# A two-layer hybrid decoder in three-part fp32r products: products paired with up group n+2, border squares and decay columns moved, and low parts of up weights made by VectorE

**Profile.** The page is one execution under the profiler, slowest core; times in us unless marked ns, Lnnn a source line. Parts: engine busy times, 40 slices in busy tenths (PEclk is TensorE's granted clock), DMA queues, the critical chain, the costliest instruction groups (busy, mean ns, idle before and its releaser), DMA issues.

```text
span 1451.1 us, 19640 instructions
## 1 busy us (share of the span) xinstructions
PE 1415.9 (98%) x7628; PEld 1191.6 (82%) x7628; DVE 839.4 (58%) x1316; ACT 678.6 (47%) x1236; POOL 558.7 (39%) x255
## 2 busy tenths in 40 slices
PE   8999999999999999999998989999999999999998
PEld 7988888747889778888887978888988978888886
DVE  5641010264244888888238346688747598777716
ACT  5232232344344644545435267764735554554442
POOL 5245435432453223332355134447536042332342
PEclk9999999999999999999999999999999999999999
DMA  6322232400335233331432133121122443323241
GB/s 243 112 87 87 92 110 87 145 30 7 111 94 197 88 116 116 116 95 51 162 100 69 51 115 117 60 88 60 38 80 81 153 133 99 113 91 116 68 151 58
DMA packets 67524, 144.69 MB, mean 100 GB/s; under 512 B 4080, under 2 KB 4464, under 8 KB 66544
## 3 DMA queue, kind: packets, MB, share of 16 engines
q1 hardware_dynamic: 64976, 134.29, 28.1%
q10 hardware_dynamic: 2464, 9.25, 1.7%
HBM read 137.22 MB, written 6.31 MB: 99 GB/s over the span
## 4 chain that ended last, share of the span: by engine, by line
PE 86%; DVE 5%; ACT 4%; POOL 2%; issue 2%; DMA 0%; DVEq 0%; ACTq 0%
PE bank L535 26%; PE bank L537 25%; PE bank L536 25%; PE bank L750 2%; POOL w_lo L414 1%; PE bank L736 1%; PE bank L927 1%; PE bank L883 1%; PE bank L588 1%; POOL side_lo L414 1%; DVE resid L1930 1%; DVE mix L1902 1%; DVE gk L2303 1%; ACT w_hi L1208 1%; PE bank L768 0%
## 5 line engine op out<-in xcount | busy, mean ns | idle before, releaser
L414 POOL TENSOR_TENSOR w_lo<-w_raw,w_hi 128x1024 fp32r<-128x1024 f32 (+1 forms) x172 | 435.4, 2555 | 755.4 <-ACT w_hi L1542 431.8
L535 PE MATMUL bank<-act_hi,w_hi 128*128 128x512 f32 (+1 forms) x816 | 293.8, 360 | 1.3 <-DVE act_lo L1970 0.6
L536 PE MATMUL bank<-act_lo,w_hi 128*128 128x512 f32 (+1 forms) x816 | 292.4, 358 | 0.0
L537 PE MATMUL bank<-act_hi,w_lo 128*128 128x512 f32 (+1 forms) x816 | 292.2, 358 | 0.0
L535 PEld LDWEIGHTS bank<-act_hi,w_hi 128*128 128x128 f32 x816 | 154.5, 189 | 24.4 <-DVE act_lo L1970 1.1
L537 PEld LDWEIGHTS bank<-act_hi,w_lo 128*128 128x128 f32 x816 | 154.3, 189 | 22.8
L536 PEld LDWEIGHTS bank<-act_lo,w_hi 128*128 128x128 f32 x816 | 154.5, 189 | 22.2
L1208 ACT ACTIVATE w_hi<-w_raw 128x1024 fp32r<-128x1024 f32 x98 | 98.5, 1057 | 150.6 <-PE bank L537 142.7
L1516 ACT ACTIVATE t_hi<-quarter 128x1024 fp32r<-128x1024 f32 x84 | 89.0, 1060 | 129.2 <-PE bank L537 110.6
L535 PE MATMUL bank<-t_hi,fast_hi 128*128 128x512 f32 x336 | 131.7, 392 | 7.1 <-issue 4.9
L537 PE MATMUL bank<-t_hi,fast_lo 128*128 128x512 f32 x336 | 130.9, 389 | 0.0
(11 more groups left out here) (298 smaller groups left out, 2704.3 us busy)
## 6 DMA issues: line engine op xcount, KB each, us to landing
w_raw<-in_mlp_w_up_dram SPq DMA_DIRECT2D x32, 1024.0 KB, 5.4
quarter<-in_mlp_w_down_dram SPq DMA_DIRECT2D x48, 512.0 KB, 4.6
w_raw<-in_ret_w_in_dram SPq DMA_DIRECT2D x22, 1024.0 KB, 5.0
w_raw<-in_gdn_w_in_dram SPq DMA_DIRECT2D x16, 1024.0 KB, 5.3
w_raw<-in_ret_w_out_dram SPq DMA_DIRECT2D x8, 1024.0 KB, 4.9
w_raw<-in_mlp_w_down_dram SPq DMA_DIRECT2D x8, 1024.0 KB, 4.9
kept<-resid SPq DMA_DIRECT2D x2, 2048.0 KB, 7.6
resid<-kept SPq DMA_DIRECT2D x2, 2048.0 KB, 8.1
```

The lines of the kernel that those rows point to most:

```text
L414: done = nc.gpsimd.tensor_tensor(LO[slot][:, kt, :], RAW[raw][:, kt, :], HI[slot][:, kt, :].bitcast(F32), ALU.subtract)
L535: pe.matmul(dst, sta_hi, mov_hi, start=first, stop=False, skip_group_check=adds)
L536: pe.matmul(dst, sta_hi, mov_lo, start=False, stop=False, skip_group_check=adds)
L537: return pe.matmul(dst, sta_lo, mov_hi, start=False, stop=last, skip_group_check=adds)
```

**Starting point.**

- time, median of 3: 1453.7 us (1453.33 to 1455.48)
- profiled execution's own time / its span: 1453.19 us / 1451.1 us
- mean granted TensorE clock: 0.995
- busy: PE, PEld: 1415.9 us (98%), 1191.6 us (82%)
- busy: DVE, ACT, POOL: 839.4, 678.6, 558.7 us
- chain that ended last: PE 86%, DVE 5%, ACT 4%, POOL 2%, issue 2%
- POOL L414 w_lo, 128x1024, x172: 435.4 us, mean 2555 ns
- DVE L2146 t_lo, 128x1024, x84: 113.4 us, mean 1350 ns
- DVE L1902 mix by gains, 128x512, x16: 26.3 us, mean 1654 ns

**Task.**

```python
D_MODEL = 1024; SEQ = 512; DEPTH = 2; D_FF = 4 * D_MODEL

def sq_relu_mlp(h, w_up, w_down):
    return jnp.square(jax.nn.relu(h @ w_up)) @ w_down
...
# gated_deltanet: decay and gate columns, from a small projection
beta = jax.nn.sigmoid(beta_raw.astype(f32))
g = -jnp.exp(a_log.astype(f32)) * jax.nn.softplus(a_raw.astype(f32) + dt_bias.astype(f32))
...
for i in range(DEPTH):
    gains = norm_gains[i]
    hn = rms_norm(h, gains[0])
    mix = retention(hn, ...) if i % 2 == 0 else gated_deltanet(hn, ...)
    h = h + rms_norm(mix, gains[1])
    ff = sq_relu_mlp(rms_norm(h, gains[2]), mlp_w_up[i], mlp_w_down[i])
    h = h + rms_norm(ff, gains[3])
```

**Change tried.** TensorE now runs product s of unit u ahead of up part s of group u+2, for all six units, so neither unit 0's products nor group 7's up parts run alone. ScalarE, VectorE and SyncE follow that order: hidden high and low parts are made a unit earlier, and chunk (2, 0) is loaded and split ahead of the block's first tile. The low parts of the up weights of groups 2 to 7 are made by VectorE (`low_up`), and GpSimd keeps the block's last four chunks (`low_plain`). Three of the four border squares come ahead of the last split on ScalarE, and VectorE multiplies a tile by its gains as soon as the next tile is taken. The decay columns' exponentials and logarithm stand after the first group's last tap on ScalarE, and VectorE makes the columns ahead of the last convolution tile of that group.

```diff
@@ SyncE, stream_mlp
                 for v in range(2):
                     chunk(v, 0)
                     chunk(v, 1)
+                chunk(2, 0)
                 sp.wait_ge(sem("acts_transposed"), TT * (2 * layer + 2))
                 sp.dma_start(kept[layer], resid[:, :, :]).then_inc(sem("resid_kept"), 16)
                 quarters(0)
-                chunk(2, 0)
                 chunk(2, 1)
-                quarters(1)
                 chunk(3, 0)
-                for u in range(1, FAST):
-                    chunk(u + 2, 1)
+                for u in range(FAST):
+                    chunk(u + 3, 1)
                     if u + 1 < FAST:
                         quarters(u + 1)
-                    chunk(u + 3, 0)
+                    chunk(u + 4, 0)
...
-                chunk(PARTS, 1)
-                chunk(PARTS + 1, 0)
                 chunk(PARTS + 1, 1)
@@ GpSimd (before: low_parts over all these chunks)
+            def low_plain(layer):
+                c1 = MLP[layer][1][1]
+                for c in range(c1, c1 + 4):
+                    pool.wait_ge(w_ready, 2 * c)
+                    low_part(c % 2, 2 * c, c % 2)
@@ TensorE, mlp
-                for p in range(7):
-                    product(0, p)
-                for u in range(1, FAST):
+                for u in range(FAST):
                     for s in range(8):
-                        up_part(u + 1, s)
                         if s < 7:
                             product(u, s)
-                for s in range(8):
-                    up_part(PARTS - 1, s)
+                        up_part(u + 2, s)
@@ ScalarE, mlp: the order of the work, cut
+                split(2, 0)
                 take_tile(0, 0)
...
+                for u in range(FAST):
+                    w, v = u + 1, u + 2
+                    take_tile(w, 3)
...
+                    t_high(u, 2)
+                    if u == 0:
+                        take_product(0)
+                    split(v, 1)
...
+                    t_high(u, 3)
...
+                    t_high(u, 5)
...
+                    split(v + 1, 0)
+                    t_high(u, 6)
+                    take_tile(v, 0)
...
+                take_tile(PARTS - 1, 3)
                 split(PARTS, 1)
+                plain_high(PARTS - 1, 3)
                 split(PARTS + 1, 0)
+                half_squares(2 * layer + 2, 0, 3)
                 split(PARTS + 1, 1)
-                half_squares(2 * layer + 2)
+                half_squares(2 * layer + 2, 3)
@@ ScalarE, DeltaNet projections (the same lines stood at the head of group 1)
                         if gi == 0 and m == 3:
+                            act.wait_ge(sem("cols_a"), 1)
+                            act.activation(ct[:, 2:4, :], ct[:, 0:2, :], ACT.Exp).then_inc(sem("cols_b"), 1)
+                            act.wait_ge(sem("rows_landed"), 48)
+                            act.activation(head_rows[:, 2, :], head_rows[:, 1, :], ACT.Exp).then_inc(sem("cols_b"), 1)
+                            act.wait_ge(sem("cols_c"), 1)
+                            act.activation(ct[:, 6, :], ct[:, 5, :], ACT.Ln).then_inc(sem("cols_d"), 1)
                             act.wait_ge(chunk_used, GDN_K[2] + 2)
                             split_one(GDN_K[1] + 4, 0)
@@ VectorE, first_half (gained(m): HALF_EPS and the multiplication of mix by the gains)
-                for m in range(TT):
-                    take_out(b, 0, m, more)
-                for m in range(TT):
+                def gained(m):
...
+                for m in range(TT):
+                    take_out(b, 0, m, more)
+                    if more and m:
+                        gained(m - 1)
+                for m in range(TT - 1 if more else 0, TT):
+                    gained(m)
@@ VectorE, mlp
+                def low_up(v, j):
+                    c = MLP[layer][0][1] + 2 * v + j
+                    if (v, j) == (2, 0):
+                        dve.wait_ge(w_ready, 2 * c)
+                    for half in range(2):
+                        dve.wait_ge(w_high, 2 * c + half + 1)
+                        kt = slice(half * CK // 2, (half + 1) * CK // 2)
+                        dve.tensor_tensor(LO[c % 2][:, kt, :], RAW[c % 2][:, kt, :], HI[c % 2][:, kt, :].bitcast(F32),
+                                          ALU.subtract).then_inc(w_ready, 1)
...
                 combine(0, S3)
                 hid_low(0, A11)
                 hid_low(0, S3)
+                low_up(2, 0)
...
+                for u in range(FAST):
+                    w, v = u + 1, u + 2
...
+                    take_product(u, 1)
+                    low_up(v, 1)
+                    if w < FAST:
+                        hid_low(w, S2)
+                    t_low(u, 3)
...
+                    take_product(u, 4)
                     t_low(u, 6)
+                    if v + 1 < PARTS:
+                        low_up(v + 1, 0)
...
@@ VectorE, DeltaNet projections
-            convolve(0)
+            convolve(0, 0, 3)
             columns_between()
             columns_after()
+            convolve(0, 3)
             convolve(1)
```

More of the change, by code:

```diff
@@ L143, in hybrid_trunk @@
                [16, 18, 20, 22, 24, 26, 28, 30, 48, 50, 52, 54, 56, 58])]
-    PLAIN_AT = [((0, 32), (24, 56)), ((0, 8), (16, 24))]
+    PLAIN_AT = [((0, 32), (24, 56)), ((0, 8), (32, 40))]
     fast_hi = [[[big(f"fast_hi{a}{b}{i}", [P, 2, 2 * P], F32R, HID_AT[a][b][i]) for i in range(7)]
@@ L461, in _ @@
             low_head(1)
-            low_parts(FIRST_CHUNK[1] + 4, FIRST_CHUNK[2])
+            low_plain(0)
             low_side(GDN_K[1], HEAD_SLOTS[2][0])
@@ L527, in _ @@
             low_head(3)
-            low_parts(FIRST_CHUNK[3] + 4, CHUNKS)
+            low_plain(1)
         @block.tensor
@@ L1260, in tail_splits, with half_squares @@
                 split_one(c0 + 4 + 3, TAIL_SLOTS[3])
-            def half_squares(b):
-                for m in range(TT):
+            def half_squares(b, first=0, last=TT):
+                for m in range(first, last):
                     act.wait_ge(emptied, 4 * (NEXT_GROUP[b] - 2) + m + 1)
@@ L1488, in hid_high @@
                         act.wait_ge(bank_full, 4 * (g0 + 2))
-                    if which == A11 and v > 1:
-                        act.wait_ge(sem("prod_full"), 14 * (FAST * layer + v - 1))
+                    if v > 1:
+                        p = [first for _, first, _ in PRODUCTS].index(which)
+                        act.wait_ge(sem("prod_full"), 2 * (7 * (FAST * layer + v - 2) + p + 1))
                     src = s3_made[:, :, :] if which == S3 else cells(relu, which)
@@ L1496, in plain_high @@
                     act.wait_ge(sem("squared"), tiles + TT * v + m + 1)
[L1497 to L1500, removed]
+                    act.wait_ge(sem("prod_full"), 14 * (FAST * layer + FAST - 1))
                     act.activation(plain_hi[layer][v - FAST][:, m, :], relu[:, m, :], ACT.Copy)\
@@ L1556, in mlp @@
                 hid_high(0, A22)
+                hid_high(0, N4)
                 t_high(0, 1)
-                hid_high(0, N4)
                 take_tile(1, 0)
@@ L1561, in mlp @@
                 take_tile(1, 2)
[L1562 to L1580, removed]
-                    t_high(u, 2)
-                    hid_high(u, S1)
-                    hid_high(u, A22)
+                for u in range(FAST):
+                    w, v = u + 1, u + 2
+                    take_tile(w, 3)
+                    if u == 0:
+                        hid_high(w, A11)
+                        hid_high(w, S3)
+                    if w < FAST:
+                        hid_high(w, A12)
+                    else:
+                        plain_high(w, 3)
+                    t_high(u, 2)
+                    if u == 0:
+                        take_product(0)
+                    split(v, 1)
+                    if w < FAST:
+                        hid_high(w, S2)
+                        hid_high(w, S1)
                     t_high(u, 3)
+                    if w < FAST:
+                        hid_high(w, A22)
                     t_high(u, 4)
-                    hid_high(u, N4)
+                    if u == 0:
+                        take_product(2, -1.0)
+                    if w < FAST:
+                        hid_high(w, N4)
+                    t_high(u, 5)
+                    if u == 0:
+                        take_product(3)
                     split(v + 1, 0)
-                    t_high(u, 5)
+                    t_high(u, 6)
                     take_tile(v, 0)
-                    t_high(u, 6)
+                    if u + 1 < FAST:
+                        t_high(u + 1, 0)
+                    else:
+                        act.wait_ge(sem("t_ready"), 7 * FAST * (layer + 1))
+                        load_gains(2 * layer + 2)
                     take_tile(v, 1)
@@ L1594, in mlp @@
                         hid_high(v, S3)
-                        t_high(u + 1, 0)
-                        take_tile(v, 2)
```

(80 more changed lines are left out.)

**Forecast.** The prediction took TensorE to bound the kernel, with only its gaps to win: 7 us at the MLP blocks' starts, 3.5 at the border and 0.8 at the key transposes, 11.3 us to 1442.4 us; it predicted 1442.5 us, range 1438.0 to 1448.0.

**Outcome.** The kernel now needs 1.2% less time.

| | before | after |
|---|---|---|
| time, median | 1454.49 us (4 runs) | 1437.52 us (4 runs, 1436.78 to 1438.55) |
| span of the profiled execution | 1451.1 us | 1434.8 us |
| busy PE, DVE, ACT, POOL | 1415.9, 839.4, 678.6, 558.7 us | 1411.8, 825.8, 676.0, 414.6 us |
| granted clock, mean | 0.995 | 0.998 |

The ratio after to before is 0.9884, with a 95% interval of 0.9867 to 0.9901: 17 us faster. Over all 13 measured executions of the kernel before its median is 1453.68 us, so the difference is nearer to 16.2 us, which is also what the two profiled spans give (16.3 us). The four executions of the changed kernel differ among themselves by 1.8 us, with a mean granted clock of 0.996 or 0.998, and the profiled one is the fastest of them.

What follows compares the result with a forecast made beforehand.

Steps and rivals of the forecast that it cites:

- TensorE bounds, only gaps can be won: Whole kernel: TensorE is busy for all of 70.00 us in an MLP block's steady part; its matmuls stay, gaps are few.
- Both blocks' gaps go: 7 us: Start of both MLP blocks: an up part between products gives VectorE twice the time for each, closing TensorE's gaps, 7 us.
- The added subtractions fit: MLP blocks: four more VectorE subtractions per unit, some 9 us in 70, fit its 11.4 us idle as GpSimd stops slowing it.
- The rival: MLP blocks: VectorE delivers each weight half late, 0.6 us at 24 chunks, costing 14.4 us, to 1456.8 us; slower: chance 0.04.
- 3.5 us at the border, part being eaten by GpSimd's work: Border after first MLP block: moving squares and multiplications forward wins 3.5 us; GpSimd's work on the next weights eats part.
- The decay columns save 0.8 us: First key transposes, a 5.05 us gap: ScalarE's split waits for banks, so earlier decay columns save only 0.8 us.

**Why the prediction was right in kind and short in size.**

The main cause of the measured 16 to 17 us is that TensorE, which bounds the kernel, lost its stops at the head of both MLP blocks: each block takes 244.83 us from its first down product to its first plain product, not 249.8, and two blocks make 9.9 of the 16.3 us by which the span fell. The border behind the first block gives 4.8 us and the DeltaNet key stage 1.6 us, of which 0.9 us is a shorter time at the lower clock that the change isn't shown to have brought.

- **"TensorE bounds, only gaps can be won."** Right. TensorE is busy all of every stretch inside the blocks after the change, and stretches that the change doesn't touch took the same time to within 0.1 us (285.08 and 285.07 us between the key stage and the second block).
- **"Both blocks' gaps go: 7 us."** The direction was right and the term too small; this is the step that failed by most. It took the idle in the busy table, 3.5 us a block, as the loss. The five stops show 3.51 us of idle but kept matmuls from starting for about 4.7 us: a matmul's record lasts 0.39 us while the next may start 0.23 us after it, which hides 0.16 us of every stop, and the start behind it is 0.07 us late. With GpSimd making the low parts in the new order, a single stop of 1.08 us idle came back per block, and the block was 1.36 us longer than in the changed kernel. At the measured 4.9 to 5.0 us per block the forecast's sum would have been 2.9 us larger, 1439.5 us, within the range still.
- **What closes the stops.** The forecast gave it all to the order, with the up part between two products doubling VectorE's time for each. The new order alone, with GpSimd's low parts, brings 3.6 us per block, and VectorE's low parts alone, in the old order, 2.2 us; together 4.9 us. What in the new order does it, the up part in between or the hidden parts made a unit earlier, no run separates. VectorE's additions fell from 1677 to 1222 ns and its hidden low parts from 1053 to 689 ns, while its additions out of a bank stayed (679 and 685 ns). The order isn't the cause of that: in the old order, with only the low parts moved to VectorE, the same groups took 1218, 685 and 681 ns:

```profile
L2159 DVE TENSOR_TENSOR mix<-mix,bank 128x512 f32<-128x512 f32 x152 | 99.1, 679 | 22.4 <-PE bank L537 21.8
L2139 DVE TENSOR_TENSOR quarter<-quarter,quarter 128x1024 f32<-128x1024 f32 x48 | 80.5, 1677 | 0.9
L2111 DVE TENSOR_TENSOR fast_lo<-relu,fast_hi 128x512 fp32r<-128x512 f32 x72 | 75.6, 1053 | 1.4 <-ACT fast_hi L1492 1.4
```
```profile
L2166 DVE TENSOR_TENSOR mix<-mix,bank 128x512 f32<-128x512 f32 x152 | 99.9, 685 | 24.0 <-PE bank L540 23.7
L2146 DVE TENSOR_TENSOR quarter<-quarter,quarter 128x1024 f32<-128x1024 f32 x48 | 58.6, 1222 | 1.2
L2176 DVE TENSOR_TENSOR w_lo<-w_raw,w_hi 128x1024 fp32r<-128x1024 f32 x48 | 56.5, 1220 | 0.0
L2116 DVE TENSOR_TENSOR fast_lo<-relu,fast_hi 128x512 fp32r<-128x512 f32 x72 | 49.4, 689 | 4.4 <-ACT fast_hi L1492 4.4
```
```profile
L2145 DVE TENSOR_TENSOR quarter<-quarter,quarter 128x1024 f32<-128x1024 f32 x48 | 58.5, 1218 | 0.9
```

  (Groups by line, first of the kernel before, then of the one after, then of the old order with VectorE's low parts: busy time, mean ns, idle before.) The Trainium skill, "SBUF — State Buffer", section "Who interferes with whom", says that a VectorE instruction with two SBUF inputs contends with a GpSimd instruction that reads SBUF, and one with at most one SBUF input does not. These rows agree on both: the two-input forms got faster when GpSimd stopped, the form with a bank as one input did not.
- **"The added subtractions fit."** Right: they take 56.5 us in all, 1220 ns each, and VectorE's busy time in the kernel still fell, from 839.4 to 825.8 us, though not through the move alone (see the last part). The rival, that VectorE would deliver weight halves late, doesn't show: no stop of TensorE inside the blocks.
- **"3.5 us at the border, part being eaten by GpSimd's work."** Too small by 1.3 us. The whole 4.18 us wait went and nothing of it was eaten: three of the four multiplications moved ahead of GpSimd's low part and took 0.68 us, not 2.8. The forecast saw the lower clock in the transposes' 1.87 us but put no price on it; they take 1.06 us now. The six matmuls behind them got 0.9 us shorter too, but that went into a wait, of which 0.62 us shows ahead of the second transposes. With the squares and multiplications at the border put back alone, the span grew by 6.5 us: the full wait was back, and so were two stretches at a granted clock of 0.50, longer in all than the one stretch of the kernel before. What the border saves by the clock is thus not a fixed sum.
- **"The decay columns save 0.8 us."** Right in size for the wait, 5.05 to 4.30 us, and in half for the reason given. ScalarE's split, which then waits for TensorE's banks, starts 0.34 us earlier; the other 0.41 us came from VectorE, which was still at the columns when ScalarE had begun the taps. The stretch behind the wait then gave 0.9 us more that no term had. This was chance as far as the traces show: with the columns put back alone 0.26 us of it returned, but with the columns early and only the low parts given back to GpSimd, the same stretch behind the same 4.30 us wait took 13.40 us, nearly the 13.48 us before, as the clock stayed low for 5.1 us and not 3.4 us.

The clock's share of the measured difference is thus about 1.7 us: 0.8 at the first transposes, 0.9 behind the key wait. The Trainium skill, "TensorE: Matmul & The Clock Gate", section "HAM oscillation — how this bites in real kernels", tells of waits behind which TensorE starts again at the lower clock, 1.2 GHz. This case agrees for the waits of 4 to 5 us: behind each the granted clock was 0.50, at the restart or within 0.7 us of it. A wait of 1.97 us was followed by 0.50 in one kernel and by 1.00 in another. With 1.7 us for the clock, 2.9 us for the stops and 0.4 us for the border (0.7 us more of the wait, less 0.3 us lost between the second and third sets of transposes), the forecast's 11.3 us would have been 16.3 us, as in the spans. The terms whose size the forecast had wrong are the stops (7 us, measured 9.9 us), by far the most, and the border (3.5 us, measured 4.8 us). What stays open is why an equal wait keeps the clock low for longer in one kernel than in another.

**What to carry to other kernels.**

Where TensorE is the bound, price a stop by the distance between two matmul starts less the usual one, not by the idle in the table: here 3.5 us of idle in five short stops were 4.7 us of the 4.9 us won. A wait of several microseconds costs its own length and then the time at the lower clock behind it, so it belongs in the sum as two terms, the second with a spread: behind one and the same wait of 4.30 us it differed by 1.1 us between three kernels. So a gain of that size seen in one trace is no proof that the edit brought it. And where a helper engine paces TensorE, look at both levers, the work per matmul and the neighbour that stretches its instructions: each alone closed part of the stops here, and one of the five went only with both.

**What the runs showed of the hardware that was not expected.**

- Moving 48 subtractions of 128x1024 from GpSimd to VectorE, with nothing else changed, lowered VectorE's busy time by 4.5 us (839.4 to 834.9 us): they cost it 56.5 us, and its two-input instructions got more than that back (the additions 22 us, the low parts of the hidden tile 26.5 us, those of the down weights 11 us). In the new order, where GpSimd had stretched them less (the additions took 1352 ns in the mean, not 1677), the same move raised its busy time by 15.2 us (810.6 to 825.8 us), and the kernel was still 2.5 us faster.
- The same border order, with the same waits of 4.17 and 1.97 us on TensorE, took 73.21 us in one kernel and 75.33 us in another, by the granted clock alone as far as the records show: it was at its lower level for 3.4 us in the first and for 5.8 us and a second time in the other.
- The same work behind the same wait of 4.30 us took 12.28, 12.57 and 13.40 us in three kernels, in step with 2.8, 3.4 and 5.1 us at the lower clock.
